# First mixer: four more weight strips by seven block products, the decay by ScalarE's exponential, scans in place, three ring buffers

### What is the reference?

```python
h = rms_norm(x, norm1_g[l])
z = h @ w_in[l]                                   # 1024 x 4608
u_pool, u_lru, u_gate = z[..., :o1], z[..., o1:o2], z[..., o2:o3]   # 512, 1024, 1024 columns
g_a = jax.nn.sigmoid(z[..., o3:o4]); g_b = jax.nn.sigmoid(z[..., o4:])
y_a = pooling_mixer(u_pool, pool_w[l], pool_scale[l]) @ proj_a[l]
y_b = rglru_mixer(u_lru, u_gate, ...) @ proj_b[l]
x = x + (g_a * y_a + g_b * y_b) @ w_out[l]

def rglru_mixer(u, gate_in, conv_w, conv_b, w_r, b_r, w_i, b_i, lam):
    xc = causal_conv(u, conv_w, width=4) + conv_b
    r = jax.nn.sigmoid(heads(xc, w_r) + b_r)
    i = jax.nn.sigmoid(heads(xc, w_i) + b_i)
    log_a = -RG_C * r * jax.nn.softplus(-lam)
    a = jnp.exp(log_a)
    mult = jnp.sqrt(-jnp.expm1(2.0 * log_a))
    bt = mult * (i * xc)
    h = scan(a, bt)                               # h[t] = a[t] * h[t-1] + bt[t]
    return h * jax.nn.gelu(gate_in)
```

### What was edited?

The strips u0, u1, g0 and ga0 are multiplied by seven products too, so that `sevenths` runs 20 pairs in the first mixer instead of 12. Pairs 0 to 3 make u, straight into the buffers that the convolution reads; pairs 4 and 5 the gate's first strip, 6 and 7 ga's first strip. The block sums of HT move to before the pooling work, into the fourth ring buffer; the strips of the mixer then go through three buffers. The decay a is taken by ScalarE's exponential, and the input's factor as (a + 1) times the root of tanh, which removes the reciprocal and three further element-wise operations of each column block (one fused operation comes in); the scan writes its result straight into `YB`, without a copy. The norm's root, the loads of x in parts (1, 2 and 5 blocks instead of 2, 2 and 4) and the order in which ScalarE and VectorE work through all this are changed with it. Later pairs only change their numbers. The core of the diff:

```diff
+        load("u0", kcols(win, 512, 512), s_pp, 14)
+        load("u1", kcols(win, 1024, 512), s_pp, 28)
+        load("g0", kcols(win, 1536, 512), s_pp, 42)
+        load("ga0", kcols(win, 2560, 512), s_pp, 56)
...
-        slot = [i % 4 for i in range(n0)]
-        slot += [(2, 3, 4, 0, 1, 5)[i % 6] for i in range(at["2v"] - n0)]
-
...
+        slot = [0, 1, 2, 0, 1, 2, 0, 1, 0, 2, 1, 0, 2, 1]
+        slot += [(3, 0, 4, 2, 1, 5)[i % 6] for i in range(at["2v"] - n0)]
...
-        ST1 = [quarter(v, i) for v in (U, sums) for i in range(2)]
+        ST1 = [quarter(ring, 12 + i) for i in range(4)]
...
+        SET0 = places(sums[:, 0:1024], sums[:, 1024:2048], AR[:, N1:N1 + 1024])
+        SETS = [SET0, places(T2[:, 0:1024], T2[:, 1024:2048], I[:, 0:1024]), SET0, places(U[:, 0:1024], U[:, 1024:2048], xr0), SET0]
...
+        STRIPS = ("u0", "u1", "g0", "ga0", "g1", "ga1", "gb0", "pb0", "gb1", "pb1", "2ga1", "2gb0", "2gb1")
...
-            for h, (k0, k1) in enumerate(((0, 2), (2, 4), (4, 8))):
+            for h, (k0, k1) in enumerate(ZPARTS):
...
+            act_first(0)
+            act_first(1)
             AC.wait_ge(s_sp, 2)
             AC.activation(c8[4], c8[3], ACT.Ln).then_inc(s_la, 1)
-            AC.wait_ge(s_g1, 16)
+            y_pool(0)
+            y_pool(1)
+            AC.wait_ge(s_xc, 1)
+            act_first(2)
+            y_pool(2)
+            y_pool(3)
+            AC.wait_ge(s_xc, 2)
+            act_first(3)
...
                 for j in range(4):
                     c = 4 * half + j
                     AC.wait_ge(s_sg, 2 * c + 1)
+                    AC.activation(TM[j], T2[:, sl(j)], ACT.Exp, scale=c8[7][:, c:c + 1]).then_inc(s_ex, 1)
+                act_first(4 + 2 * half)
...
-                    AC.wait_ge(s_w1, 4 * half + j + 1)
-                    AC.activation(T2[:, sl(j)], T2[:, sl(j)], ACT.Sqrt, scale=4.0).then_inc(s_rt, 1)
...
+                    AC.wait_ge(s_th, c + 1)
+                    AC.activation(T2[:, sl(j)], T2[:, sl(j)], ACT.Sqrt).then_inc(s_rt, 1)
+                if not half:
+                    act_first(5)
+            for p in (4, 5):
+                act_pair(p, ACT.Gelu_apprx_tanh)
+            act_first(7)
+            for p in (6, 7):
+                act_pair(p, ACT.Sigmoid)
...
             PE.wait_ge(s, n)
             product(r1, 0, a11, b11)
+            if p == 0:
+                PE.wait_ge(s_ht, 4)
             PE.wait_ge(s_ws, 4 * (p // 2) + 4)
             product(r2, 0, z2, t2)
             product(r3, 0, z1, t1)
             product(r3, 1, z3, t3)
-            PE.wait_ge(s_pa, pa0(p) + 1)
+            PE.wait_ge(s_pa, pa_first(p))
             product(r1, 1, a12, b21)
             PE.wait_ge(s_pv, 5 * p + 1)
             product(r2, 1, a22, t4)
...
-            def pooled():
-                PE.wait_ge(s_p1, 16)
-                for g in range(4):
-                    PE.wait_ge(s_zz, g + 1)
-                    b = bank[(5 + g) % 8]
-                    matmuls(b[:, :], [(p1("poolw", g * P, P), Z[:, sl(g)])]).then_inc(s_yp, 1)
-
...
+            def pooled(g):
+                PE.wait_ge(s_zz, g + 1)
+                if g >= 2:
+                    PE.wait_ge(s_ypo, g - 1)
+                matmuls(bank[yp_bank(g)][:, :], [(p1("poolw", g * P, P), Z[:, sl(g)])]).then_inc(s_yp, 1)
+
+            def gates(half):
                 for j in range(4):
                     c = 4 * half + j
                     for i, name in enumerate(("wr", "wi")):
                         t = 2 * j + i
-                        if half == 0:
-                            PE.wait_ge(*((s_ypo, t + 1) if t < 4 else (s_ul, t - 3)))
-                        else:
-                            PE.wait_ge(*((s_ul, t + 5) if t < 4 else (s_sg, t + 5)))
+                        if t == 0:
+                            PE.wait_ge(s_pv, 25 if half else 15)
+                        elif t == (0 if half else 3):
+                            PE.wait_ge(s_ypo, 4)
+                        elif t >= 5:
+                            PE.wait_ge(s_sg, 8 * half + t - 4)
                         PE.wait_ge(s_xc, c + 1)
-                        b = bank[lru_bank(half, 4 + t)]
-                        matmuls(b[:, :], [(p1(name, c * P, P), XC[:, sl(j)])]).then_inc(s_ri, 1)
+                        matmuls(bank[ri_bank(half, t)][:, :], [(p1(name, c * P, P), XC[:, sl(j)])]).then_inc(s_ri, 1)
+
             pa, sa, na = weights("pa", 4)
...
-
-            for p in range(12):
-                if p == 0:
-                    PE.wait_ge(s_gl, 4)
-                    PE.wait_ge(s_gas, 4)
-                    PE.wait_ge(s_ht, 4)
-                elif p == 1:
-                    PE.wait_ge(s_m, 4)
-                    PE.wait_ge(s_gas, 5)
-                else:
+            ya = Count()
+
+            def y_a(p):
+                for c in reversed(st_cols(p)):
+                    if ya.n >= 2:
+                        PE.wait_ge(s_m, ya.n - 1)
+                    matmuls(bank[ya_bank(ya.n)][:, :], cols(pa, c * P, YP, 4)).then_inc(s_ya, ya())
+
+            PE.wait_ge(R1.h, 8)
+            for p in range(20):
+                if p == 1:
+                    PE.wait_ge(R1.sd, 1)
+                    PE.wait_ge(s_up, 2)
+                elif p in (2, 3):
                     PE.wait_ge(s_pv, 5 * p - 5)
-                if p == 6:
+                elif p == 4:
+                    PE.wait_ge(s_pv, 20)
+                elif p in (5, 7):
+                    PE.wait_ge(s_sg, 8 if p == 5 else 16)
+                elif p == 6:
+                    PE.wait_ge(s_pv, 30)
+                elif p > 7:
+                    PE.wait_ge(s_pv, 5 * p - 5)
+                if p == 14:
                     PE.wait_ge(s_ht, 8)
                 sevenths(p)
...
+                if p in (1, 2):
+                    if p == 1:
+                        PE.wait_ge(s_p1, 16)
+                    pooled(2 * p - 2)
+                    pooled(2 * p - 1)
+                elif p in (3, 5):
+                    gates(p // 4)
+                elif p in (6, 7, 10, 11):
+                    if p == 6:
+                        PE.wait_ge(sa, na)
+                        PE.wait_ge(s_sg, 16)
+                    y_a(p)
...
+            for i in range(4):
+                w_sum(0, i)
             rs = TM[3]
             DV.wait_ge(R1.sd, 1)
             op(DV.reciprocal(rs, rs))
             for k in range(KT):
                 DV.tensor_tensor(HT[:, sl(k)], XG0[k], rs, ALU.mult).then_inc(R1.h, 1)
+            DV.wait_ge(R1.h, 8)
+            h_sums(HT, ST1, 0)
+            DV.wait_ge(s_la, 1)
+            DV.tensor_scalar(c8[3], c8[2], 1.0, None, ALU.add).then_inc(s_sp, 1)
             DV.wait_ge(s_pl, 6)
             DV.wait_ge(s_p1, 16)
             for g in range(4):
+                DV.wait_ge(s_z, g + 1)
+                DV.tensor_tensor(UP[g][:, 16:528], bank[(5 + g) % 8][:, :], rs, ALU.mult).then_inc(s_up, 1)
...
+            for i in range(4):
+                w_sum(1, i)
...
+            def conv(c):
+                xc, u = XC[:, sl(c % 4)], Up[c % 4]
+                DV.tensor_scalar(xc, u[:, 0:512], p1("convw", 4 * c, 1), p1("convb", c, 1), ALU.mult, ALU.add)\
+                    .then_inc(s_dv, dv())
+                for s in range(1, 3):
+                    DV.wait_ge(s_dv, dv.n)
+                    DV.scalar_tensor_tensor(xc, u[:, s:s + 512], p1("convw", 4 * c + s, 1), xc, ALU.mult, ALU.add)\
+                        .then_inc(s_dv, dv())
+                DV.wait_ge(s_dv, dv.n)
+                DV.scalar_tensor_tensor(xc, u[:, 3:515], p1("convw", 4 * c + 3, 1), xc, ALU.mult, ALU.add)\
+                    .then_inc(s_xc, 1)
+
...
+            def states(half):
                 for j in range(4):
                     c = 4 * half + j
...
-                for j in range(4):
-                    c = 4 * half + j
-                    inv = TM[j]
-                    DV.wait_ge(s_th, c + 1)
-                    DV.tensor_scalar(inv, T2[:, sl(j)], 1.0, None, ALU.add).then_inc(s_w1, 1)
-                    DV.wait_ge(s_w1, c + 1)
-                    DV.reciprocal(inv, inv).then_inc(s_dv, dv())
-                    DV.wait_ge(s_sg, 2 * c + 2)
-                    DV.wait_ge(s_xc, c + 1)
-                    DV.tensor_tensor(I[:, sl(j)], I[:, sl(j)], XC[:, sl(j)], ALU.mult).then_inc(s_dv, dv())
-                    DV.wait_ge(s_dv, dv.n)
-                    DV.wait_ge(s_ri, 2 * c + 2)
-                    DV.tensor_scalar(XC[:, sl(j)], inv, 2.0, 1.0, ALU.mult, ALU.subtract).then_inc(s_dv, dv())
                     DV.wait_ge(s_rt, c + 1)
-                    DV.tensor_tensor(T2[:, sl(j)], T2[:, sl(j)], inv, ALU.mult).then_inc(s_dv, dv())
-                    DV.wait_ge(s_dv, dv.n)
+                    op(DV.scalar_tensor_tensor(T2[:, sl(j)], TM[j], 1.0, T2[:, sl(j)], ALU.add, ALU.mult))
                     DV.tensor_tensor(I[:, sl(j)], I[:, sl(j)], T2[:, sl(j)], ALU.mult).then_inc(s_bt, 1)
                 if not half:
```

(208 more changed lines are left out.)

277 lines of the change are left out of this document (87 added, 190 removed).

### Where does the old version spend its time?

One profiled execution on the slowest core, in us unless ns is written; L12 is line 12 of the kernel. 1 busy time (PEld: TensorE's weight loads), 2 busy tenths in 40 slices (PEclk: granted clock), 3 DMA queues, 4 the chain that ended last, 5 costly groups with the idle time before them and its releaser, 6 DMA issues.

```text
span 1991.5 us, 20108 instructions
## 1 busy us (share of the span) xinstructions
PE 1825.0 (92%) x8646; PEld 820.9 (41%) x8646; DVE 630.3 (32%) x1148; ACT 263.8 (13%) x481; POOL 59.8 (3%) x72
## 2 busy tenths in 40 slices
PE   8999999989999989999999999888888888888886
PEld 3446787543323354567554333222222223222222
DVE  5787454343122347964232101111110101111012
ACT  2322100210000046031020000000000000000001
POOL 0000000023110010000000000000000000000000
PEclk9999999989999999999989999999999999999998
DMA  8321043369999922123558999999999999999996
GB/s 261 111 85 43 31 180 120 132 217 395 423 425 394 380 102 85 43 69 137 213 198 341 415 428 427 427 429 427 427 428 427 427 428 427 429 427 427 429 427 269
DMA packets 88158, 593.01 MB, mean 298 GB/s; under 512 B 24832, under 2 KB 26240, under 8 KB 56832
## 3 DMA queue, kind: packets, MB, share of 16 engines
q1 hardware_dynamic: 79360, 563.24, 69.0%
q0 software_dynamic: 4544, 14.68, 2.1%
q10 hardware_dynamic: 4160, 13.75, 1.7%
HBM read 579.06 MB, written 12.59 MB: 297 GB/s over the span
## 4 chain that ended last, share of the span: by engine, by line
PE 64%; DMA 29%; DVE 4%; issue 2%; ACT 1%; POOL 0%; DVEq 0%; ACTq 0%; SPq 0%
PE ps L253 25%; DMA ring<-in_w_up 12%; DMA AR<-in_w_up 11%; PE ps L1295 11%; PE ps L2504 9%; PE ps L2478 7%; PE ps L809 3%; PE ps L2117 3%; DMA ring<-in_w_down 2%; DMA AR<-in_w_down 2%; DMA ring<-in_exp_w_gate 2%; PE ps L267 2%; PE ps L2012 1%; PE ps L2459 1%; PE ps L714 1%
## 5 line engine op out<-in xcount | busy, mean ns | idle before, releaser
L253 PE MATMUL ps<-AR,ring 128*128 128x512 f32 (+1 forms) x1160 | 384.8, 488 | 2.7 <-DVE AR L2308 2.4
L2618 DVE TENSOR_TENSOR XT<-XT,ps 128x512 f32<-128x512 f32 x128 | 82.0, 684 | 784.0 <-PE ps L2459 784.0
L253 PEld LDWEIGHTS ps<-AR,ring 128*128 128x128 f32 x1160 | 220.2, 190 | 157.8 <-issue 138.3
L2478 PE MATMUL ps<-ring,AR 128*64 128x512 f32 x1008 | 229.1, 597 | 46.6 <-DMA ring<-in_w_up 31.3
L2478 PE MATMUL ps<-AR 128*64 128x512 f32 x1040 | 235.8, 597 | 29.8 <-DMA AR<-in_w_up 24.6
L1295 PE MATMUL ps<-ring,AR 128*32 128x512 f32 x1536 | 250.1, 601 | 6.7 <-DMA ring<-in_exp_w_gate 2.5
L2478 PEld LDWEIGHTS ps<-ring,AR 128*64 128x64 f32 x1008 | 68.7, 136 | 199.3 <-issue 114.3
L2478 PEld LDWEIGHTS ps<-AR 128*64 128x64 f32 x1040 | 71.9, 137 | 189.7 <-issue 122.0
L253 PE MATMUL ps<-AR 128*128 128x256 f32 (+6 forms) x664 | 137.9, 356 | 7.6 <-DVE AR L1122 3.1
L2504 PE MATMUL ps<-ring,AR 128*64 128x512 f32 x496 | 126.2, 660 | 2.7 <-ACT AR L2543 1.4
L1295 PE MATMUL ps<-AR 128*32 128x512 f32 x768 | 125.1, 595 | 0.0
(11 more groups left out here) (383 smaller groups left out, 1244.2 us busy)
## 6 DMA issues: line engine op xcount, KB each, us to landing
AR<-in_w_gate SPq DMA_DIRECT2D x33, 2048.0 KB, 34.7
AR<-in_w_down SPq DMA_DIRECT2D x33, 2048.0 KB, 35.4
ring<-in_w_up SPq DMA_DIRECT2D x32, 2048.0 KB, 35.1
AR<-in_w_up SPq DMA_DIRECT2D x32, 2048.0 KB, 35.0
ring<-in_w_gate SPq DMA_DIRECT2D x31, 2048.0 KB, 31.6
ring<-in_w_down SPq DMA_DIRECT2D x31, 2048.0 KB, 35.4
ring<-in_exp_w_gate SPq DMA_DIRECT2D x15, 2048.0 KB, 10.9
ring<-in_w_in SPq DMA_DIRECT2D x14, 2048.0 KB, 8.7
```

Of the source, the lines that this page charges most:

```text
L253: x = PE.matmul(ps, l, r, start=i == 0, stop=i == len(pairs) - 1)
L2478: x = PE.matmul(GU[2 * m + f // 2][64 * (f % 2):64 * (f % 2) + 64, :], XS[n // 2 % 2][:, k * P + 64 * b:k * P + 64 * b + 64], w[:, kk_, f ...
L2618: DV.tensor_tensor(XK[:, o:o + T], XK[:, o:o + T], co_bank(i)[:, :], ALU.add).then_inc(d_co, 1)
```

### How long did it take before?

| | |
|---|---|
| time, median of 3 runs | 1994.25 us (1994.2 to 2001.5) |
| profiled execution, its own time | 1992.84 us |
| its span | 1991.5 us |
| mean granted TensorE clock | 0.977 of full |
| busy share of the span, TensorE / VectorE / ScalarE / GpSimd | 92% / 32% / 13% / 3% |
| chain that ended last, shares | TensorE 64%, DMA 29%, VectorE 4% |
| DMA share between 100 and 250 us | 0.11 to 0.24 |
| DMA share between 450 and 600 us | 0.98 to 1.01 |
| records of plain 512-column products (L253) from 25 to 335 us | 320 + 40, for 180 products of the program |
| busy time from 0 to 800 us, TensorE / VectorE / ScalarE | 769.45 / 378.02 / 158.19 us |

### What was predicted before the run?

The prediction took TensorE to bound the kernel between 40 and 341 us. About 70 us of idle against 13.5 saved gave 56 us at the output projection, about 52 us net, hence 2046 us, range 2018 to 2066.

### What happened to the run time?

New time over old: 1.0297, so slower.

The changed kernel takes 2057.49 us (median of 4 runs, 2056.34 to 2057.78) against 1997.88 us before (4 runs): 59.6 us more, a ratio of 1.0297 with a 95% interval of 1.0271 to 1.0322. The forecast was 2046 us, range 2018 to 2066.

The account below looks back on a forecast made before the run.

Parts of the forecast that it names:

- The bound of the kernel before: Between 40 and 341 us TensorE is full in every stretch and bounds the kernel; the output projection follows after 0.98 us.
- The saving of the seven products: On TensorE, a pair takes 12.0 us by seven products instead of 13.6 us; eight pairs save about 13.5 us.
- The four waits: TensorE idles before pairs 0, 2, 4 and 6 for about 13, 10, 27 and 20 us, together about 70 us.
- ScalarE's part ahead of the fourth addition: Before pair 6, ScalarE's exponential, tanh and root are among the work behind about 20 us of TensorE idle.
- Its rival: VectorE's work overlaps TensorE far better, idle stays near 10 us, time ends at 1988 us; faster was given 0.04.
- The sum at the output projection: About 70 us of idle against 13.5 saved makes the output projection 56 us later, a little less where the norm starts earlier.
- What comes back later: Behind the projection, experts keep the DMA engines near full, so little is won back: about 52 us net loss.

### Why was the prediction right in direction and size, and which of its steps missed?

**The main cause.** The change makes the kernel 59.6 us slower (1997.88 to 2057.49 us) because, in the first mixer, TensorE stands still four times for 62.4 us in all (11.75, 8.72, 23.67 and 18.31 us). Each time the last two of a pair's seven products wait for the first addition of the pair's join (the additions by which VectorE puts the seven results together). The addition takes 0.42 us, but VectorE works through its list in order, and ahead of it stand the pooling, the convolutions, the transposes of x, the states and scans, and the sums of the next strip. Moving sixteen of those sums behind the first additions and changing nothing else made each wait 4.8 us shorter, the time of four sums, and the kernel came to 2040.12 us. So the order of VectorE's list is shown as the cause for 19.2 of the 62.4 us. For the other 43.2 us it is read from the trace, in which VectorE is busy for 59.9 of 62.1 us within the four waits; no run moved that work. Ahead of the fourth addition a part is not VectorE's: it waits 7.90 us for ScalarE's exponentials, tanh and root before it can begin the states.

**The bound of the kernel before: right.** The prediction said that TensorE was full between 40 and 341 us, so that any idle time there would add to the end in full. With the new decay alone put into the kernel before, VectorE's work between 100 and 150 us fell from 43.26 to 25.65 us, TensorE did the same 118 records in that window, and the kernel took 1997.69 us, 1.0008 of before (0.9996 to 1.002). Taking 26.8 us of reciprocals from VectorE is worth nothing measurable where TensorE sets the time.

**The saving of the seven products: right, and small.** The prediction took 13.5 us for eight pairs; its own figures for a pair, 13.6 and 12.0 us, give 12.8. At full clock groups of eight records of 256 columns start 1.73 us apart in the trace, so a pair, which is 56 such records, takes 12.1 us. Plain, a pair is 32 records of 512 columns, 0.429 us apart (234 records in 100.42 us before the change), which is 13.7 us. Eight pairs thus save 13 us.

**The four waits: right in place and cause, three of them too long.** Predicted were about 13, 10, 27 and 20 us, 70 in all; measured were 11.75, 8.72, 23.67 and 18.31 us. The 13 us also held the block sums of the normalized activations; these made a wait of their own, of 2.54 us, right behind the first pair's first product, and with it the figure was 1.3 us too low. The other three were 9 to 15% too high, and the idle time comes to 65 us instead of 70. ScalarE's part ahead of the fourth addition was in the prediction too. Its rival, in which VectorE's work overlaps so well that only 10 us of idle remain, did not come true; by its two terms, 10 us of idle and 13.5 saved, it gives 1991 us and not 1988.

**The clock: missed.** The prediction left out that the clock falls in such a wait. Behind each of the four, the first eight records took 3.7 to 3.8 us instead of 1.89, at a granted clock of 0.50, the lower of the engine's two levels (1.2 and 2.4 GHz). With products that nobody reads run through the waits, the granted clock stayed at 1.00, the records behind the waits took 1.99 us and the output projection began 7.6 us sooner. This agrees with the Trainium skill, "TensorE: Matmul & The Clock Gate", section "What's actually happening": the lower clock is the default, and activity releases the higher one.

**The sum at the output projection: right because errors cancel.** Waits 62.4, the wait for the block sums 2.5, the clock 7.6, less 13 for the saved products and less 2.9 because the first products start at 37.29 us instead of 40.15 us, make 56.6 us; measured were 58.0 us (340.91 to 398.92), so 1.4 us stay unexplained. The prediction had 56 us from 70 of idle and 13.5 saved. It had 5 us too much idle, named the earlier start without counting it, and left out the clock's 7.6 us; that these came out nearly even is luck.

**What comes back later: wrong.** The prediction expected 52 us at the end, a little less than at the projection. The medians differ by 59.6 us (61.1 us if all 13 runs of the kernel before are taken): nothing is won back. In the profile the stage from the first expert's first product to the write of the experts' rows takes 265.2 us, against 258.2 us before, and the profiled spans differ by 63.3 us. But with the new decay alone and all strips as before, that stage took 264.3 us (428.27 to 692.57 us) with no loss at the end that could be measured. So these few us are not a consequence of the delay in front. Against that kernel the changed one begins the output projection 59.1 us later (398.92 instead of 339.79 us) and takes 59.8 us longer. In the changed kernel there is a stretch around 518 to 526 us in which TensorE's records come at about a quarter of their usual rate (25 in 10 us), with "issue" as the only reason shown. The kernel with the new decay alone has it too (26 records from 458.3 to 468.3 us), and the profile of the kernel before does not. What it is stays open.

**How much belongs to which strip.** With u alone computed plainly again, and everything else of the change left in, the kernel took 2035.76 us: 21.7 us came back. The two longest waits stayed at 23.68 and 18.30 us, because their two ends only move together. VectorE's work ahead of these additions begins with the products by the heads' weights, which TensorE makes just before the pair: before the gate's strip TensorE began to wait 21.2 us sooner (111.6 instead of 132.8 us), and VectorE finished the last gated input as much sooner (its start 103.7 instead of 124.9 us). In the kernel before, the plain products of u's second strip and of the gate's first strip needed no VectorE at that point, and TensorE worked through them meanwhile. That those plain products filled the time is read from the program's order and from the full windows; a run with the gate's and ga's strips alone made plain was not tried.

As the Trainium skill has it, in "Perfetto Trace Analysis", section "Optimization Strategies", it is the engines that block the critical path that have to be optimized when the matmul engine is idle waiting for them. The trace agrees, and shows that a window's average can hide such an engine: VectorE was busy for only 29.87 us of 50 between 100 and 150 us, but from the start of the last gated input to the end of the addition (124.93 to 156.43 us) for 30.82 of 31.50 us.

### What carries over to other kernels?

A scheme that saves products but asks another engine for an addition between them is cheap only where that engine reaches the addition in time. Write the helper engine's list beside the main engine's and add up what stands ahead of each addition that is waited for: 13 us of saved products were paid with 62 us of waits on additions of 0.42 us. Work that nobody needs yet, such as the sums of the next strip, goes behind the addition that is waited for, which won 17.4 us here without removing an instruction; and plain products that need no helper are worth keeping for the time in which the helper is busy: with u by plain products again, 21.7 us came back.

### What did the runs show of the hardware?

A wait of 8.72 us was as good as one of 23.67 us at bringing down the clock: behind either, eight records took 3.78 us instead of 1.89, at a granted clock of 0.50. With the sums moved, one wait was only 3.92 us, and the eight records behind it still took 3.56 us (0.53). Products that nobody reads, run through the waits, avoided it, although gaps of up to 0.46 us remained between them and the real work. The windows show it too: from 50 to 100 us the mean granted clock was 0.78 with the waits in, and 1.00 with these products.
